# Depthwise-convolution taps moved between VectorE and GpSimd in a two-layer hybrid transformer kernel

## Chip, cores and metric

One Trainium2 chip, all 8 cores. Each core computes one sequence of the batch and nothing is exchanged between cores. The metric is device time in microseconds (us) of the slowest core. Short names of the engines: PE (TensorE), DVE (VectorE), ACT (ScalarE), POOL (GpSimd), SP (SyncE).

## What is computed

The reference runs two layers over x of shape (8, 2048, 1024); the middle of a layer, cut to what matters here:

```python
x = x + 0.5 * swiglu(rms_norm(x, ffn1_norm[l]), ffn1_w1[l], ffn1_w2[l])
# hybrid mixer on h = rms_norm(x, mix_norm[l])
proj = h @ w_in + b_in                       # parts pa, pb, pc, pg
xa = causal_depthwise_conv(pa[..., :512], lru_conv_w, lru_conv_b)          # 4 taps
y_a = (rg_lru(xa, ...) * gelu(pa[..., 512:])) @ lru_w_out
y_b = mla_branch(cq, ckv, kpe, positions, ...)                             # causal attention, 8 heads
c = pc[..., :512] * sigmoid(pc[..., 512:])
c = causal_depthwise_conv(c, dw_w, dw_b)                                   # 31 taps, 512 channels
y_c = silu(layer_norm(c, ln_g, ln_b)) @ w_pw + b_pw
merged = gates[0] * y_a + gates[1] * y_b + gates[2] * y_c
x = x + merged @ w_out
x = x + 0.5 * swiglu(rms_norm(x, ffn2_norm[l]), ffn2_w1[l], ffn2_w2[l])
```

Two names recur below. A **tap** is one term of the 31-tap convolution on a tile of 128 channels and 512 positions: multiply the shifted input by a weight per channel, add to the sum. A tile needs 31 of them, a chunk of 512 positions has 4 tiles, so 124.

## The kernel before

Activations lie with channels on the 128 partitions and 512 positions along the free axis. A layer has three parts: feed-forward 1, the mixer over four chunks of 512 positions (tg 0 to 3), feed-forward 2. Each engine has its own program, a list of instructions in the order in which the code is written, with counted semaphores between engines. Nothing reorders them at run time, so the place of a call in `pe_...`, `act_...`, `dve_...` and `pool_program` is its place in the queue of that engine.

The mixer runs as: `..._first` (projections, LRU, keys, values, queries of chunk 0), then for each chunk `..._attend` (attention) and `..._tail` (gates and output projections of the three branches, with the projections and the LRU of the next chunk n between them, then `w_out`, then the next chunk's queries).

- **Taps.** `dve_taps` is a generator of single taps: tiles 0 and 1 by turns, then tiles 2 and 3 by turns (`acc[0]` and `acc[1]` hold the sums in float32; tap 30 writes the bfloat16 result into `cc`). `some_taps(n)` takes the next n from it and queues them on DVE at that place. A tap is one SCALAR_TENSOR_TENSOR of line 1318 with two float32 inputs in SBUF (`cb` and `acc`). The taps of a chunk start in the tail of the chunk before (20 of them), go on between the heads of attention (`per` = 3, 6, 9, 11 for tg 0 to 3), then between the steps of its own tail, and `some_taps(124)` queues what is left.
- **Attention.** Each head has 2tg+2 score tiles. PE makes scores and value products, ACT the exponentials and the reciprocal of the sums (lines 1066 and 1056), DVE multiplies the head's result (line 1478, one instruction a head, behind that head's taps). The result's PSUM bank and the reciprocal's tile are reused, so a head's product has to be made before ACT and PE get through the next head or the one after.
- **Layer norm of the convolution.** PE sums `cc` over channels (line 750) once all four tiles are done; this comes in the tail after the next chunk's keys and values. ACT then squares the tiles (line 806), behind its exponentials for the next chunk's LRU, and PE sums the squares (line 493).
- **The next chunk's first pieces in the tail.** After four steps of branch b, DVE takes `dve_kpe` (line 1333), `dve_xa` (line 1415), `dve_lat_sums` (line 1347).
- **POOL** issues every weight load (line 289) into a ring of four buffers: load n waits until the last user of load n-4 is done. It also copies keys (line 303, 64x4096) and the convolution's halo of 30 columns (line 330).
- **Scratch.** `tin[l][0]` and `tin[l][1]` are two float32 tiles used for the input of the 4-tap convolution, `tin[l][0]` also in `dve_lat_sums`.

## Time and profile before

| | us |
|---|---|
| Median of 3 runs | 3837.21 (3835.11 to 3837.25) |
| The profiled execution, its own time | 3841.5 |
| Its span, slowest core (core 3) | 3840.0 |
| Spans of the 8 cores | 3812.5 to 3840.0 |
| Busy in the span: PE | 3305.0 (86%) |
| DVE | 1880.6 (49%) |
| ACT | 1347.9 (35%) |
| POOL | 390.6 (10%) |
| Share of the chain that ended last: PE / DVE / ACT / issue | 69% / 10% / 6% / 12% |

Busy shares are means over stages that have different limits. The stages of layer 0, from the timeline of PE (first score product to last value product for attention): first chunk to 609.5, attention of chunks 0 to 3 at 609.5 to 629.0, 841.0 to 876.8, 1066.7 to 1117.9 and 1296.1 to 1360.8, each followed by its tail. Layer 1 repeats this some 1884 us later, with attention stages of 19.4, 36.4, 52.2 and 67.2 us.

### The profile page before, as it was taken

The page shows a single profiled execution, that of the slowest core. Times are in us where ns is not written, and L with a number is a line of the kernel's source. Part 1 is how long each engine was busy: PE and PEld are TensorE (multiplying, and loading weights), DVE is VectorE, ACT ScalarE, POOL GpSimd, SP SyncE. Part 2 cuts the span into 40 slices and gives each one's busy share as a digit, 9 for nine tenths or more (in the row PEclk, how much of TensorE's full clock was granted, in tenths as well). Part 3 has the DMA queues.
Part 4 walks back from the last instruction along what each step waited for, and adds up shares of the span by engine and source line. Part 5 has one row for each costly group of instructions (what it writes and reads, how often), then busy time and mean ns, then how long its engine had stood idle before and what let it go on. Part 6 is the DMA issues. An engine that isn't in the chain of part 4 may idle for free.

```text
span 3840.0 us, 45792 instructions; the slowest of 8 cores (3812.5 to 3840.0 us)
## 1 busy us (share of the span) xinstructions
PE 3305.0 (86%) x14920; PEld 1445.4 (38%) x14920; DVE 1880.6 (49%) x2904; ACT 1347.9 (35%) x2091; POOL 390.6 (10%) x693
## 2 busy tenths in 40 slices
PE   6999986488687899999999999684868878999998
PEld 2444432133232334444444444231323323444443
DVE  4221228777786882121211322568878669622213
ACT  2111135355564661111111111553645557311111
POOL 0000010111101010000000001110011110100000
...
DMA packets 108757, 344.61 MB, mean 90 GB/s; under 512 B 11760, under 2 KB 12016, under 8 KB 106480
## 3 DMA queue, kind: packets, MB, share of 16 engines
...
q8 instruction: 128, 2.10, 0.2%
q14 instruction: 101, 0.83, 0.1%
...
## 4 chain that ended last, share of the span: by engine, by line
PE 69%; issue 12%; DVE 10%; ACT 6%; DMA 3%; DVEq 0%; POOL 0%; ACTq 0%; SPq 0%; POOLq 0%
PE ps L469 48%; PE ps L553 16%; DVE acc L1318 3%; PE ps L690 2%; PE ps L671 2%; ACT pt L1066 1%; PE ps L525 1%; DMA wp<-wgb 1%; DVE x L1195 1%; DVE g L1502 1%; DMA wp<-winC 1%; ACT pt L806 1%; DMA x<-xT 1%; DVE cb L1549 0%; ACT x L987 0%
## 5 line engine op out<-in xcount | busy, mean ns | idle before, releaser
L469 PE MATMUL ps<-arena,wp 128*128 128x512 bf16 x6080 | 1327.4, 380 | 3.6 <-DVE arena L1195 3.6
L469 PEld LDWEIGHTS ps<-arena,wp 128*128 128x128 bf16 x6080 | 595.6, 98 | 723.3 <-issue 9.4
L1220 DVE TENSOR_TENSOR arena<-g,ps 128x512 bf16<-128x512 f32 x352 | 242.1, 688 | 930.2 <-PE ps L469 908.4
L1318 DVE SCALAR_TENSOR_TENSOR acc<-cb,svecs,acc 128x512 f32<-128x512 f32 x928 | 634.5, 743 | 0.8
L553 PE MATMUL ps<-arena,wp 128*128 128x512 bf16 x2816 | 621.9, 383 | 0.0
L848 ACT ACTIVATE g<-ps 128x512 f32<-128x512 f32 x352 | 210.2, 597 | 972.6 <-PE ps L469 972.5
L469 PE MATMUL ps<-x,wp 128*128 128x512 bf16 (+1 forms) x1536 | 380.3, 393 | 46.3 <-DVE x L1195 19.2
L469 PE MATMUL ps<-hm,wp 128*128 128x512 bf16 (+1 forms) x1472 | 365.4, 402 | 50.1 <-DMA wp<-wl 13.5
L553 PEld LDWEIGHTS ps<-arena,wp 128*128 128x128 bf16 x2816 | 277.2, 99 | 338.5 <-issue 12.6
L1232 DVE SCALAR_TENSOR_TENSOR x<-ps,x 128x512 f32<-128x512 f32 x128 | 88.4, 690 | 450.9 <-PE ps L553 450.9
L1066 ACT ACTIVATE pt<-ps 128x1024 bf16<-128x1024 f32 x320 | 260.9, 909 | 9.5 <-PE ps L671 6.7
L469 PEld LDWEIGHTS ps<-x,wp 128*128 128x128 bf16 (+1 forms) x1536 | 153.2, 101 | 249.0 <-issue 87.7
L469 PEld LDWEIGHTS ps<-hm,wp 128*128 128x128 bf16 (+1 forms) x1472 | 149.2, 103 | 248.7 <-issue 99.6
L690 PE MATMUL ps<-pt,arena 128*128 128x512 bf16 (+3 forms) x640 | 175.2, 356 | 75.6 <-ACT pt L1066 71.9
L1085 ACT ACTIVATE g<-ps,svecs 128x512 f32<-128x512 f32 x192 | 130.0, 686 | 245.9 <-PE ps L469 241.9
L806 ACT ACTIVATE pt<-x 128x512 bf16<-128x512 f32 x264 | 148.2, 618 | 176.2 <-PE ps L525 103.7
L289 POOL DMA_DIRECT2D wp<-wgb x192 | 101.3, 528 | 1067.4 <-PE ps L469 1066.7
L469 PE MATMUL ps<-mo,wp 128*128 128x512 bf16 x704 | 183.9, 390 | 25.1 <-DVE cc L1377 21.3
L289 POOL DMA_DIRECT2D wp<-w_a x152 | 80.5, 530 | 870.6 <-PE ps L469 600.2
L289 POOL DMA_DIRECT2D wp<-w_b x152 | 80.2, 528 | 859.0 <-PE ps L469 572.8
L750 PE MATMUL ps<-cc,ones_bf 128*128 128x512 bf16 x32 | 11.2, 430 | 128.3 <-DVE cc L1318 125.0
L525 PE MATMUL ps<-pt,ones_bf 128*128 128x512 bf16 x224 | 73.0, 405 | 54.7 <-ACT pt L806 50.5
...
## 6 DMA issues: line engine op xcount, KB each, us to landing
...
```

The costliest lines, as they stand in the source:

```text
L289: G.e.dma_start(out=dst, in_=src).then_inc(*self.w[n % 4].up(name, 16))
L469: mm = P.e.matmul(ps[0:M, :], lhsT=lhs[k], rhs=rhs[k], start=(k == 0), stop=(k == n - 1))
L525: P.e.matmul(self.psum[b], lhsT=self.ones_bf[:, :], rhs=self.sq[n % 4], start=(k == 0), stop=(k == 7)).then_inc(*s.p_sq.up((nid, tg, k)))
L553: mm = P.e.matmul(self.psum[banks[tc]], lhsT=wv[:, i, :], rhs=self.mid[:, f, tc * TC:(tc + 1) * TC], start=(f == 0), stop=(f == NFC - 1))
L690: mm = P.e.matmul(pO[:, q0:512], lhsT=self.V[:, kb, h // 2, 64 * (h % 2):64 * (h % 2) + 128], rhs=self.pt[t][:, col:col + 512 - q0], start ...
L806: A.e.activation(out=self.sq[n % 4], in_=src, func=AF.Square).then_inc(*s.a_sq.up(label))
L848: A.e.activation(out=self.g[n % 3][:, :], in_=self.psum[self.bank[(F, f, tc, "g")]], func=AF.Silu).then_inc(*s.a_sg.up((F, f, tc)))
L1066: A.e.activation(out=self.pt[n % 3][:, 0:w], in_=self.pair[n % 3][:, 0:w], func=AF.Exp, scale=SCALE).then_inc(*s.a_pt.up((c, h, i)))
L1085: A.e.activation(out=self.g[i % 3][:, :], in_=self.ps((c, "g", br, o)), func=AF.Sigmoid, bias=self.vcol(l, "b_G", br * 8 + o)).then_inc(*s ...
L1220: V.e.tensor_tensor(out=self.mid[:, f, tc * TC:(tc + 1) * TC], in0=self.g[n % 3][:, :], in1=self.psum[self.bank[(F, f, tc, "u")]], op=ALU. ...
L1232: V.e.scalar_tensor_tensor(out=xo, in0=self.psum[self.bank[(F, o, tc)]], scalar=0.5, in1=xo, op0=ALU.mult, op1=ALU.add).then_inc(*s.v_x.up ...
L1318: V.e.scalar_tensor_tensor(out=(self.cc[:, j, :] if tap == 30 else acc[:, 0:TC]), in0=cb[:, tap:tap + TC], scalar=self.vcol(l, "dw_w", 31 ...
```

## The change

1. POOL makes the first 10, 16, 20 or 24 taps (tg 0 to 3) of tile 3 of each chunk. It does so after it has issued the first four gate weights of the chunk, which waits for the last query product, so beside attention; the other weight loads of the tail stand behind. POOL has no multiply-add form here, so a tap is a product into `tin[l][0]` (TENSOR_SCALAR) and an addition into `tin[l][1]` (TENSOR_TENSOR), each waiting for the one before. DVE takes POOL's sum over with one addition of the bias into `acc[1]` in the place of tile 3's tap 0, waits there for POOL's last tap, and skips tile 3's taps below that number.
2. `some_taps` has other counts in the tail: 3 for 2 between the steps of branch a, 14 ahead of `dve_kpe`, 3 after it and 3 after `dve_xa`, 2 for 3 in the second half of branch b, and, of the next chunk's, 4 for 2 between the steps of branch c and 6 for 4 behind them (30 ahead of attention for 20).
3. The first chunk of a layer: PE makes the LRU gates and tiles 2 and 3 of branch a, then keys and values, and only then all four convolution inputs; loads, ACT and DVE follow that order. ACT makes the exponentials of tiles 0 and 1 ahead of keys and values. DVE takes 4 taps for 8 at its first place.

```diff
+POOL_TAPS = (10, 16, 20, 24)
...
-            for part in ("lat", ("A", 0), ("A", 1), ("C", 0), ("C", 1), ("A", 2), ("A", 3), "kv", ("C", 2), ("C", 3), "q"):
+            for part in ("lat", ("A", 0), ("A", 1), ("A", 2), ("A", 3), "kv", ("C", 0), ("C", 1), ("C", 2), ("C", 3), "q"):
...
+            def first_taps(c):
+
+                part, total = self.tin[l][0][:, 0:TC], self.tin[l][1][:, 0:TC]
+                G.wait_ge(s.v_c, (c, 3))
+                G.wait_ge(s.v_lru, (c, 3, "xa"))
+                for tap in range(POOL_TAPS[c[1]]):
+                    out = total if tap == 0 else part
+                    G.wait_ge(*G.mine)
+                    G.e.tensor_scalar(out=out, in0=self.cb[3][:, tap:tap + TC], scalar1=self.vcol(l, "dw_w", 93 + tap), scalar2=None,
+                                      op0=ALU.mult).then_inc(*s.g_tap.up((c, tap, "product")))
+                    if tap > 0:
+                        G.wait_ge(s.g_tap, (c, tap, "product"))
+                        G.e.tensor_tensor(out=total, in0=total, in1=part, op=ALU.add).then_inc(*s.g_tap.up((c, tap)))
+
             for tg in range(NTC):
                 c, nx = (l, tg), (l, tg + 1)
+                upto(("gb", c, 0, 3))
+                first_taps(c)
                 if tg + 1 < NTC:
                     upto(("gb", c, 1, 5))
                     keys(nx)
...
             A.wait_ge(s.v_lru, ((l, tg - 1), j + 2, "xa"))
+            A.wait_ge(s.v_conv, ((l, tg - 1), 3, POOL_TAPS[tg - 1] - 1))
...
         self.act_table(A, AF.Gelu_apprx_tanh)
-        self.act_gelu(A, c, (0, 1))
-        self.act_conv_in(A, c, 0)
         self.act_cast(A, c, 0)
         self.act_cast(A, c, 1)
-        self.act_conv_in(A, c, 1)
+        self.act_gelu(A, c, (0, 1))
         self.act_xa_in(A, c, 2)
         self.act_xa_in(A, c, 3)
         self.act_tanh(A, c, (0, 1))
+        self.act_exps(A, c, (0, 1))
         self.act_kv(A, c)
+        self.act_table(A, AF.Gelu_apprx_tanh)
+        self.act_conv_in(A, c, 0)
+        self.act_conv_in(A, c, 1)
+        self.act_cast(A, c, 2)
+        self.act_cast(A, c, 3)
         self.act_conv_in(A, c, 2)
         self.act_conv_in(A, c, 3)
-        self.act_exps(A, c, (0, 1))
-        self.act_cast(A, c, 2)
-        self.act_cast(A, c, 3)
-        self.act_pair_1(A, c)
+        self.act_gelu(A, c, (2, 3))
+        self.act_tanh(A, c, (2, 3))
+        self.act_exps(A, c, (2, 3))
...
+                else:
+
+                    V.wait_ge(s.g_tap, (c, POOL_TAPS[tg] - 1))
+                    V.e.tensor_scalar(out=self.acc[1][:, 0:TC], in0=self.tin[l][1][:, 0:TC], scalar1=self.vcol(l, "dw_b", 3), scalar2=None,
+                                      op0=ALU.add).then_inc(*s.v_conv.up((c, 3, POOL_TAPS[tg] - 1)))
                 yield
             for tap in range(1, 31):
                 for j in js:
+                    if j == 3 and tap < POOL_TAPS[tg]:
+                        continue
...
             if o == 6:
                 next(steps)
             else:
-                self.some_taps(2)
+                self.some_taps(3)
...
         if n is not None:
+            self.some_taps(14)
             self.dve_kpe(V, n)
+            self.some_taps(3)
             self.dve_xa(V, n, (0, 1))
+            self.some_taps(3)
             self.dve_lat_sums(V, n)
         else:
             next(steps)
         for o in range(4, 8):
-            self.some_taps(3)
+            self.some_taps(2)
             add_b(o, 1)
...
             if o >= 4:
-                self.some_taps(2)
-        self.some_taps(4)
+                self.some_taps(4)
+        self.some_taps(6)
         self.dve_ix(V, n, (2, 3))
```

How the instructions stand in the queues, at three places. In these rows L1318 and L1346 are the tap of before and of after, L1478 and L1504 the product of a head, L1308 and L1329 tap 0 of a tile, L469 and L488 the matrix products.

**DVE and POOL, attention of chunk 1.** DVE before, the fifth to the last head:

```order
306 L1318 SCALAR_TENSOR_TENSOR acc<-cb,svecs,acc 128x512 x6
307 L1478 TENSOR_TENSOR mo<-ps,g 64x512
308 L1318 SCALAR_TENSOR_TENSOR acc<-cb,svecs,acc 128x512 x6
309 L1478 TENSOR_TENSOR mo<-ps,g 64x512
310 L1318 SCALAR_TENSOR_TENSOR acc<-cb,svecs,acc 128x512 x4
311 L1318 SCALAR_TENSOR_TENSOR cc<-cb,svecs,acc 128x512 x2
312 L1478 TENSOR_TENSOR mo<-ps,g 64x512
313 L1308 TENSOR_SCALAR acc<-cb,svecs 128x512 x2
314 L1318 SCALAR_TENSOR_TENSOR acc<-cb,svecs,acc 128x512 x4
315 L1478 TENSOR_TENSOR mo<-ps,g 64x512
```

DVE after, the fourth to the sixth head:

```order
310 L1346 SCALAR_TENSOR_TENSOR acc<-cb,svecs,acc 128x512 x6
311 L1504 TENSOR_TENSOR mo<-ps,g 64x512
312 L1346 SCALAR_TENSOR_TENSOR acc<-cb,svecs,acc 128x512 x6
313 L1504 TENSOR_TENSOR mo<-ps,g 64x512
314 L1346 SCALAR_TENSOR_TENSOR cc<-cb,svecs,acc 128x512 x2
315 L1329 TENSOR_SCALAR acc<-cb,svecs 128x512
316 L1334 TENSOR_SCALAR acc<-x,svecs 128x512
317 L1346 SCALAR_TENSOR_TENSOR acc<-cb,svecs,acc 128x512 x2
318 L1504 TENSOR_TENSOR mo<-ps,g 64x512
319 L1346 SCALAR_TENSOR_TENSOR acc<-cb,svecs,acc 128x512 x6
```

POOL after, ahead of and in the same attention (L332 the product, L336 the addition, L292 the weight loads):

```order
65 L292 DMA wp<-wq 128x1536 x2
66 L292 DMA wp<-wgb 128x1536 x4
67 L332 TENSOR_SCALAR x<-cb,svecs 128x512 x2
68 L336 TENSOR_TENSOR x<-x 128x512
69 L332 TENSOR_SCALAR x<-cb,svecs 128x512
70 L336 TENSOR_TENSOR x<-x 128x512
71 L332 TENSOR_SCALAR x<-cb,svecs 128x512
```

L1334 is the takeover of POOL's sum: it stands ahead of the product of the sixth head, and all DVE work of the last three heads stands behind it. POOL has 16 products and 15 additions in that chunk.

**PE, first chunk of layer 0.** Before, from the sums of squares to the queries (`mo,gw` are the LRU gates, `hm,wp` projections, `q,wp` and `wp,q` keys and values, `mo,wp` queries):

```order
21 L493 MATMUL ps<-pt,ones_bf 128x512 x5
22 L469 MATMUL ps<-hm,wp 128x512 x32
23 L469 MATMUL ps<-mo,gw 128x512 x4
24 L469 MATMUL ps<-hm,wp 128x512 x32
25 L469 MATMUL ps<-q,wp 128x512 x8
26 L469 MATMUL ps<-wp,q 128x512 x8
27 L469 MATMUL ps<-hm,wp 128x512 x32
28 L469 MATMUL ps<-mo,gw 128x512 x4
29 L469 MATMUL ps<-mo,wp 128x512 x24
```

After:

```order
21 L512 MATMUL ps<-pt,ones_bf 128x512 x5
22 L488 MATMUL ps<-mo,gw 128x512 x4
23 L488 MATMUL ps<-hm,wp 128x512 x32
24 L488 MATMUL ps<-q,wp 128x512 x8
25 L488 MATMUL ps<-wp,q 128x512 x8
26 L488 MATMUL ps<-hm,wp 128x512 x64
27 L488 MATMUL ps<-mo,gw 128x512 x4
28 L488 MATMUL ps<-mo,wp 128x512 x24
```

The first pair of gates stands directly behind the sums of squares, and the 64 products of the convolution's input stand together behind keys and values.

**DVE, end of the tail of chunk 0.** Before, the last two steps of branch c (L1569, L1572) and the next chunk's taps up to `dve_ix` (L1434):

```order
271 L1318 SCALAR_TENSOR_TENSOR acc<-cb,svecs,acc 128x512 x2
272 L1569 SCALAR_TENSOR_TENSOR g<-ps,svecs,g 128x512
273 L1572 TENSOR_TENSOR arena<-arena,g 128x512
274 L1318 SCALAR_TENSOR_TENSOR acc<-cb,svecs,acc 128x512 x6
275 L1434 SCALAR_TENSOR_TENSOR x<-x 128x512 x2
```

After, with the same steps as L1598, L1601 and L1460:

```order
277 L1346 SCALAR_TENSOR_TENSOR acc<-cb,svecs,acc 128x512 x4
278 L1598 SCALAR_TENSOR_TENSOR g<-ps,svecs,g 128x512
279 L1601 TENSOR_TENSOR arena<-arena,g 128x512
280 L1346 SCALAR_TENSOR_TENSOR acc<-cb,svecs,acc 128x512 x10
281 L1460 SCALAR_TENSOR_TENSOR x<-x 128x512 x2
```

Six more taps stand ahead of `dve_ix`, and with it ahead of the additions to x and the queries.

## Rows read from the trace of the kernel before

**Rows 1.** Waits, whole span: engine and line, whom for, total us, times, longest us.

```profile
PE ps L750 <- DVE cc L1318: 125.0, 4, 40.5
```

**Rows 2.** Timeline of PE: start, us, instruction, count, [idle before <-releaser].

```profile
769.76 1.25 PE L750 MATMUL ps<-cc,ones_bf 128*128 128x512 bf16 x2 [40.54 <-DVE cc L1318]
...
954.10 0.61 PE L469 MATMUL ps<-mo,gw 128*128 128x512 bf16 x2 [1.45 <-DVE g L1502]
957.95 0.59 PE L469 MATMUL ps<-mo,gw 128*128 128x512 bf16 x1 [3.24 <-DVE g L1502]
...
974.89 0.59 PE L750 MATMUL ps<-cc,ones_bf 128*128 128x512 bf16 x2 [0.75 <-ACT arena L1007]
...
1009.65 2.92 PE L469 MATMUL ps<-cc,wp 128*128 128x512 bf16 x12 [1.77 <-ACT cc L1128]
...
1217.36 1.02 PE L750 MATMUL ps<-cc,ones_bf 128*128 128x512 bf16 x4 [0.75 <-ACT arena L1007]
...
1242.13 2.92 PE L469 MATMUL ps<-cc,wp 128*128 128x512 bf16 x12 [3.11 <-ACT cc L1128]
```

**Rows 3.** Timeline of DVE in the tail of chunk 0.

```profile
644.33 0.69 DVE L1492 TENSOR_TENSOR arena<-g,ps 128x512 f32<-128x512 f32 x1 [1.83 <-PE ps L469]
...
686.17 0.74 DVE L1333 SCALAR_TENSOR_TENSOR x<-ps,svecs,x 32x512 f32<-32x512 f32 x1 [12.78 <-PE ps L469]
...
694.79 0.55 DVE L1415 TENSOR_SCALAR x<-x,svecs 128x512 f32<-128x512 f32 x1 [5.53 <-ACT x L918]
```

**Rows 4.** The page's group of taps; timeline of DVE, attention of chunk 1.

```profile
L1318 DVE SCALAR_TENSOR_TENSOR acc<-cb,svecs,acc 128x512 f32<-128x512 f32 x928 | 634.5, 743 | 0.8
...
850.43 0.68 DVE L1478 TENSOR_TENSOR mo<-ps,g 64x512 bf16<-64x512 f32 x1 [3.17 <-ACT g L1056]
851.04 4.05 DVE L1318 SCALAR_TENSOR_TENSOR acc<-cb,svecs,acc 128x512 f32<-128x512 f32 x6
855.12 0.69 DVE L1478 TENSOR_TENSOR mo<-ps,g 64x512 bf16<-64x512 f32 x1
```

**Rows 5.** Windows, attention of chunks 2, 3: stretch, us, busy by engine, clock, DMA.

```profile
1066.70:1118.00 51.30, 41.74 (x219) 18.04 (x220) 49.28 (x78) 48.43 (x62) 0.53 (x1) 0.97 0.28 83
1296.00:1361.00 65.00, 55.33 (x284) 22.67 (x284) 62.70 (x98) 62.96 (x78) 0.53 (x1) 1.00 0.14 42
```

**Rows 6.** POOL: one group, one line (min/median/max ns), timeline, DVE beside it.

```profile
L303 POOL CAST arena<-x 64x4096 bf16<-64x4096 f32 x8 | 28.8, 3597 | 49.2 <-DVE x L1340 49.2
...
L330 POOL COPY cb<-cb x24: 208/209/4978, 729.0 to 3103.8; 128x30 f32<-128x30 f32 x24
...
728.99 1.34 POOL L330 COPY cb<-cb 128x30 f32<-128x30 f32 x2
...
1217.72 1.22 POOL L330 COPY cb<-cb 128x30 f32<-128x30 f32 x4
...
2860.02 5.32 POOL L330 COPY cb<-cb 128x30 f32<-128x30 f32 x2
...
2858.89 6.05 DVE L1318 SCALAR_TENSOR_TENSOR acc<-cb,svecs,acc 128x512 f32<-128x512 f32 x9
```

**Rows 7.** Timeline of DVE and PE ahead of the attention of chunk 1.

```profile
818.27 4.06 DVE L1318 SCALAR_TENSOR_TENSOR acc<-cb,svecs,acc 128x512 f32<-128x512 f32 x6
...
841.02 0.38 PE L671 MATMUL ps<-cc,arena 128*128 128x512 bf16 x1 [1.64 <-DVE q L1377]
```

**Rows 8.** Timeline of PE, ACT and DVE in the first chunk of layer 0.

```profile
590.21 1.86 PE L469 MATMUL ps<-mo,gw 128*128 128x512 bf16 x4 [18.11 <-ACT mo L927]
...
606.95 2.72 PE L469 MATMUL ps<-mo,wp 128*128 128x512 bf16 x6 [9.37 <-DVE cc L1377]
...
561.22 4.91 ACT L1007 ACTIVATE arena<-ps 64x512 bf16<-64x512 f32 x8
...
579.88 1.30 DVE L1442 TENSOR_TENSOR x<-x 128x512 f32<-128x512 f32 x2 [6.14 <-ACT x L993]
...
606.14 2.45 DVE L1377 TENSOR_TENSOR cc<-ps,x 128x512 bf16<-128x512 f32 x4
```

More of the change, by code:

```diff
@@ L93 @@
 DVE_SEMS = "v_h v_mid v_x v_set v_lru v_rope v_lat v_kpe v_kv v_c v_conv v_q v_ln v_ot v_mg v_xm v_fin".split()
-POOL_SEMS = "g_set g_kpe g_halo".split()
+POOL_SEMS = "g_set g_kpe g_halo g_tap".split()
 DMA_SEMS = "d_ident d_mask d_glob d_gw d_out d_rope d_ropew w0 w1 w2 w3 d_vecs0 d_vecs1 d_x0 d_x1 d_x2 d_x3 d_x4 d_x5 d_x6 d_x7 d_p0 d_p1 d_xs d_xl0 d_xl1".split()
@@ L637, in pe_first @@
         self.pe_lat_ss(P, c)
-        for j in range(2):
-            self.pe_conv_v(P, c, j)
-            self.pe_conv_g(P, c, j)
         self.pe_gates(P, c, 0)
@@ L645, in pe_first @@
         self.pe_kv(P, c)
-        for j in range(2, 4):
+        for j in range(4):
             self.pe_conv_v(P, c, j)
@@ L1307, in dve_taps @@
                     V.wait_ge(s.v_conv, (c, j - 2))
-                V.e.tensor_scalar(out=self.acc[j % 2][:, 0:TC], in0=self.cb[j][:, 0:TC], scalar1=self.vcol(l, "dw_w", 31 * j),
-                                  scalar2=self.vcol(l, "dw_b", j), op0=ALU.mult, op1=ALU.add).then_inc(*s.v_conv.up((c, j, 0)))
+                if j < 3:
+                    V.e.tensor_scalar(out=self.acc[j % 2][:, 0:TC], in0=self.cb[j][:, 0:TC], scalar1=self.vcol(l, "dw_w", 31 * j),
+                                      scalar2=self.vcol(l, "dw_b", j), op0=ALU.mult, op1=ALU.add).then_inc(*s.v_conv.up((c, j, 0)))
+                else:
+                    V.wait_ge(s.g_tap, (c, POOL_TAPS[tg] - 1))
+                    V.e.tensor_scalar(out=self.acc[1][:, 0:TC], in0=self.tin[l][1][:, 0:TC], scalar1=self.vcol(l, "dw_b", 3), scalar2=None,
+                                      op0=ALU.add).then_inc(*s.v_conv.up((c, 3, POOL_TAPS[tg] - 1)))
                 yield
@@ L1384, in dve_first @@
         self.dve_lat(V, c)
-        self.dve_conv_in(V, c, 0)
-        self.dve_conv_in(V, c, 1)
         self.dve_ix(V, c, (0, 1))
-        self.dve_conv_in(V, c, 2)
-        self.dve_conv_in(V, c, 3)
         self.dve_u(V, c, (0, 1))
@@ L1393, in dve_first @@
         self.dve_xa(V, c, (2, 3))
+        for j in range(4):
+            self.dve_conv_in(V, c, j)
         self.taps = self.dve_taps(V, c)
-        self.some_taps(8)
+        self.some_taps(4)
         self.dve_ix(V, c, (2, 3))
@@ L1595, in dve_tail @@
             if o >= 4:
-                self.some_taps(2)
-        self.some_taps(4)
+                self.some_taps(4)
+        self.some_taps(6)
         self.dve_ix(V, n, (2, 3))
@@ L1641, in build @@
              self.v_q, self.v_ln, self.v_ot, self.v_mg, self.v_xm, self.v_fin) = (sems[n] for n in DVE_SEMS)
-            self.g_set, self.g_kpe, self.g_halo = (sems[n] for n in POOL_SEMS)
+            self.g_set, self.g_kpe, self.g_halo, self.g_tap = (sems[n] for n in POOL_SEMS)
             (self.d_ident, self.d_mask, self.d_glob, self.d_gw, self.d_out, self.d_rope, self.d_ropew) = (sems[n] for n in DMA_SEMS[:7])
```

## Prediction, written before the changed kernel was run

> **What bounds the kernel now.** I read the waits of the whole span first. PE waits 125.0 us for the last convolution tile, in four waits of up to 40.5 us [rows 1]. That is what the change is after. The timeline of PE then tells where these waits are: 40.5 us in the tail of chunk 0, the rest (22 each) in that of chunk 1, none in chunks 2 and 3, and layer 1 repeats it [rows 2]. Next comes what stands behind such a wait. From the first layer-norm product to the first product on `cc` PE needs 34.8 us in chunk 1 (974.9 to 1009.7) and 24.8 in chunk 2, where DVE is not waited for [rows 2]. So with all taps on time chunk 1 gains 10.0 us and not 22, because ACT's work for the next chunk is next. Third, attention: DVE goes through a head's taps and its product without idle time in chunk 1, 4.05 and 0.69 us of a head of 4.7 [rows 4], and is busy for 49.3 of 51.3 us in chunk 2 and 62.7 of 65.0 in chunk 3 [rows 5]. Attention has no room on DVE: what delays a tap there delays the head.
>
> A tap lasts 0.74 us and costs DVE 0.66 in a run of taps ((4.05 - 0.74) / 5) [rows 4].
>
> **The sum, for one layer, doubled at the end.**
>
> *First chunk.* PE waits 18.1 us for the casts of tiles 2 and 3, which follow DVE's work on tiles 0 and 1, and 9.4 us for DVE's first query product [rows 8]. ACT's exponentials for tiles 0 and 1 stand behind keys and values, which ACT takes up at 561.2, and DVE gets them at 579.9. Moved ahead, they come some 12 us sooner. Against it, the gates now wait for casts where PE had convolution products to make (about 4 us), keys and values (7 us of ACT) come behind the exponentials, and all four convolution inputs stand ahead of the last gates. Following the chain by these durations, DVE's queries start at about 596 instead of 606.1. I take -10, between -3 and -16. PE's own load waits stay.
>
> *Chunk 0, attention to layer norm.* DVE is late here whatever PE does, so DVE's own line counts. POOL's ten taps take nine off DVE: -6.0. Four taps fewer were made ahead: +2.7. Taps now fill idle time: one more in each of seven gaps of branch a, of 0.6 to 1.8 us like that at 644.3 (-4.5); 14 taps, 9.3 us, in the 12.8 us ahead of `dve_kpe`; 3 in the 5.5 us behind it (-2.0) [rows 3]. Together -15.8. The new order then costs nothing, since PE still waits at the layer norm. Blocking by POOL (below): +7.7. Sum -11.4.
>
> *Handing over to chunks 1, 2 and 3.* From 816.8 to the queries DVE has no idle time, and PE waits for its queries at 841.0 [rows 7]. Ten more taps stand in this stretch; four fall into idle time, six do not: +4.0 for each of three chunks, +12.0.
>
> *What a POOL tap costs.* No row has these operations on POOL. A copy of 30 columns takes 0.208 us alone and a cast of 4096 takes 3.60 [rows 6], so 0.83 ns a column and 0.18 us fixed: 0.61 us for the product. For the addition the ends are 0.61 (second input free) and 1.04 us (both inputs one after the other); I take 1.04: copy and cast show one column per step for one input, and no row shows POOL reading two at once. Between two copies that wait for each other lie 0.13 us ((1.22 - 4 x 0.208) / 3). A tap is 1.91 us, so POOL alone needs 17.9, 29.4, 37.0 and 44.7 us.
>
> *Blocking.* The copy takes 0.21 us at its median but up to 4.98 us, and this one began at 2860.0 inside nine back-to-back taps of DVE that ended at 2864.9, as did the copy [rows 6]. So a POOL instruction that reads SBUF does not run beside a tap. The other direction, DVE waiting for POOL, no row shows, since a 30-column copy holds nothing for long. Its ends are 0 and the whole POOL instruction (1.65 us a tap). I take the time per column (0.43 and 0.85 us) less 0.13 us, my allowance for the part of its 0.66 us in which a DVE tap does not read: 0.30 for the product and 0.72 for the addition, 1.02 us per POOL tap. That follows the copy, the nearest row, which is kept out for whole instructions.
> The Trainium skill, SBUF — State Buffer, "Who interferes with whom", states this as a lock held for a whole instruction by VectorE (two SBUF inputs) or a GpSimd instruction that reads SBUF, the second to come waiting. The copy agrees for one side. By it the taps moved are not free for DVE; without it the sum would be that of the first rival.
> GPSIMD Engine Reference of the Trainium skill, "Performance versus the Vector engine", gives 4497 ns for an addition of 2048 float32 columns, thus an estimate of 1.2 us for 512; with it the sum would be about +60 us in place of +31.
>
> *Chunk 1.* POOL finishes about when DVE comes to the takeover (33 taps and five products: 28.5 us alone, 39 with blocking). Fourteen taps meet DVE's taps: +14.3, less the 3.2 us for which DVE was idle at 850.4 [rows 4]: +11.1. The tail gains 10.0 at the layer norm. Only 31 taps are left for it, gone before branch b's second half, so PE's waits of 1.45 and 3.24 us for DVE there go too [rows 2]: -4.7. Sum -3.6.
>
> *Chunk 2.* DVE comes to the takeover after 33 taps and three products, 25.6 us, or 41 with 15 blocked taps (+15.3). POOL has made some 17 of 20 by then, and DVE waits 5.3 us more, with the heads' products behind it. Less 2.0 us of idle [rows 5] this is +18.6. The tail gains the same 4.7 and nothing at the layer norm. Sum +13.9.
>
> *Chunk 3.* The same 41 us, then 6.8 POOL taps of 1.91 us alone: 13 us. DVE is 28.3 us late, but has 71 taps in this stage and not 88 (-11.2) and 2.3 us of idle time [rows 5]. Sum +14.8; its tail waits for no tap.
>
> -10.0 - 11.4 + 12.0 - 3.6 + 13.9 + 14.8 = +15.7 a layer, +31.4 in all. POOL's loads are covered: each block of taps ends before attention does, and PE has four weights in hand. If that cover went, PE would wait at the fifth gate. The profiled execution took 3841.5 us, so 3872.9; against the median of 3837.2 it is **3868.6 us**.
>
> **Rivals.** (1) *DVE isn't held up.* Then only the takeover can stop it. Chunk 0 gives -19.1, chunk 1 -14.7, chunk 2 waits 11.4 us (37.0 - 25.6) and gives +4.7, chunk 3 19.1 - 13.5 = +5.6. With -10.0 and +12.0 that is -21.5 a layer: 3794 us. For it: the nine taps that kept the copy out went on at their own pace (6.05 us, 8 x 0.66 + 0.74) [rows 6]. Against it: the exclusion that this copy shows. An addition of 0.61 us with blocking (0.30 twice a tap, no wait at the takeover) lands close by, at 3804: -10.0 - 15.2 + 12.0 - 8.9 + 4.7 + 0.9 a layer. It is the case on the other side. The price decides: between 0.61 us (-33 us in all) and 1.04 us (+31) the sum crosses zero where POOL's addition takes 0.83 us and blocks accordingly.
> (2) *POOL starves.* If each POOL instruction waits like the 4.98 us copy, POOL works only in DVE's gaps. DVE runs freely to the takeover and then waits for nearly all of POOL's work: 22.7 us in chunk 1, 31 in chunk 2, 27 net in chunk 3. -10.0 - 19.1 + 12.0 + 8.0 + 26.3 + 27.0 = +44 a layer: 3925 us, and the weights of chunk 0's tail come late behind POOL's taps. Against it: two copies beside running taps, at 729.0, took 1.34 us together, so each waited for one tap at most [rows 6].
> (3) *The gains cancel the losses*, with a price between (1) and the forecast: 3830 to 3845.
>
> **Chances.** Forecast (3845 to 3905) 0.49, rival 1 with its neighbour (3780 to 3830) 0.29, rival 2 (3905 to 3950) 0.12, rival 3 0.10. The range from 3795 to 3925 leaves out the lower half of rival 1 and the upper half of rival 2. A measurement of this kernel can tell about 0.2% from no change, so faster 0.29, same 0.10, slower 0.61.
>
> **What would show it.** In the profile after: taps of DVE (line 1346) that last well over 0.74 us in attention, POOL's additions near 1.0 us when DVE is idle; attention of chunks 1 to 3 about 48, 70 and 80 us long for 36, 51 and 65; DVE idle ahead of line 1334 in chunks 2 and 3 by 5 and 13 us and almost none in chunk 1; the layer-norm wait of chunk 0 near half of 40.5 and that of chunk 1 gone, with ACT's squares next; the first chunk 10 us shorter. The prediction is wrong if taps keep their 0.74 us, if attention keeps its length, or if the first chunk gains far more.

## Result and profile after

The changed kernel is slower: 4019.2 and 4019.45 us, 1.048 [1.045, 1.051] times the time before. The forecast was 3868.6 us, within 3795 to 3925; +31 us was expected and +182 came. (Times here and below are those of executions in which no die ran at a lower clock than the other.) The profiled execution took 4019.45 us, its span is 4017.9 us (core 5).

Stages of layer 0, read from the timeline of PE: the start and length of each attention, and the way from one attention's start to the next. The lengths run to the end of the last value product of the last head; the ends given for the kernel before, and with them its lengths of 19.5, 35.8, 51.2 and 64.7 us, leave out its last 2 to 3 us. A layer ends with the attention of chunk 3, as its tail waits for no tap.

| us | before | after | difference | forecast (handing over included) |
|---|---|---|---|---|
| First chunk, to the attention of chunk 0 | 609.5 | 605.9 | -3.6 | -10.0 |
| Chunk 0 (attention, then tail) | 231.5 (22.4) | 219.7 (25.0) | -11.8 | -7.4 |
| Chunk 1 | 225.7 (39.0) | 238.4 (63.0) | +12.7 | +0.4 |
| Chunk 2 | 229.4 (53.5) | 270.6 (92.0) | +41.2 | +17.9 |
| Chunk 3, attention alone | 67.0 | 119.6 | +52.6 | +14.8 |

The sum is +91.1 us against +15.7. Layer 1, read in the same way, gives +83.2 (attention of 25.0, 62.6, 91.3 and 120.7 us for 22.6, 39.6, 54.5 and 69.5). Nearly all of the miss is in the attention of chunks 1 to 3. The first row needs care, as PE comes to this chunk's projections at 521.5 for 517.8, before anything that the change touches; from there to PE's last wait for a query it takes 81.9 us for 89.2, which is 7.3 less.

Waits of the whole span, after; the columns are those of [rows 1]:

```profile
PE ps L706 <- DVE mo L1504: 238.8, 31, 49.4
DVE acc L1334 <- POOL x L336: 181.2, 6, 48.8
```

The four layer-norm waits of [rows 1], 125.0 us, have become two of 22.0. In their place PE now waits 238.8 us for heads' products (L1504), where before it waited 2.6 us in all, and DVE waits 181.2 us for POOL's last addition at the takeover (L1334), once in each of the chunks 1 to 3 of both layers. The layer-norm wait that is left, and PE's three waits in the first chunk, from the timeline of PE, after:

```profile
549.75 1.87 PE L488 MATMUL ps<-mo,gw 128*128 128x512 bf16 x4 [9.86 <-ACT mo L944]
570.29 1.01 PE L488 MATMUL ps<-wp,q 128*128 128x512 bf16 x2 [7.03 <-ACT arena L1024]
603.42 2.72 PE L488 MATMUL ps<-mo,wp 128*128 128x512 bf16 x6 [10.19 <-DVE cc L1405]
754.02 1.25 PE L766 MATMUL ps<-cc,ones_bf 128*128 128x512 bf16 x2 [21.99 <-DVE cc L1346]
```

Now POOL and DVE side by side in the attention of chunk 1. Timeline of POOL, after (start, us, instruction, count, [idle before <-releaser]):

```profile
853.95 1.30 POOL L336 TENSOR_TENSOR x<-x 128x512 f32<-128x512 f32 x1
855.42 1.81 POOL L332 TENSOR_SCALAR x<-cb,svecs 128x512 f32<-128x512 f32 x1 [0.17 <-POOL x L336]
857.37 1.30 POOL L336 TENSOR_TENSOR x<-x 128x512 f32<-128x512 f32 x1
...
865.67 1.56 POOL L332 TENSOR_SCALAR x<-cb,svecs 128x512 f32<-128x512 f32 x1 [0.17 <-POOL x L336]
867.38 1.26 POOL L336 TENSOR_TENSOR x<-x 128x512 f32<-128x512 f32 x1
868.81 1.56 POOL L332 TENSOR_SCALAR x<-cb,svecs 128x512 f32<-128x512 f32 x1 [0.17 <-POOL x L336]
```

Timeline of DVE, after, same stretch:

```profile
854.16 0.69 DVE L1504 TENSOR_TENSOR mo<-ps,g 64x512 bf16<-64x512 f32 x1
854.88 6.10 DVE L1346 SCALAR_TENSOR_TENSOR acc<-cb,svecs,acc 128x512 f32<-128x512 f32 x6
861.01 0.68 DVE L1504 TENSOR_TENSOR mo<-ps,g 64x512 bf16<-64x512 f32 x1
...
863.68 0.69 DVE L1329 TENSOR_SCALAR acc<-cb,svecs 128x512 f32<-128x512 f32 x1
881.31 0.49 DVE L1334 TENSOR_SCALAR acc<-x,svecs 128x512 f32<-128x512 f32 x1 [16.95 <-POOL x L336]
881.71 1.60 DVE L1346 SCALAR_TENSOR_TENSOR acc<-cb,svecs,acc 128x512 f32<-128x512 f32 x2
```

Three things are to be seen. First, while both work, a POOL tap takes 3.42 us (853.95 to 857.37, start to start), and six DVE taps take 6.10 us where they took 4.05 [rows 4]. A head lasts 6.85 us for 4.7; POOL makes two taps in it, so each costs DVE about 1.05 us. Second, from 864.4 on DVE stands still for 16.95 us at the takeover, and there POOL makes taps with nobody beside it: 3.14 us each (865.67 to 868.81). So POOL is slow by itself, and not mainly because DVE holds it up. The forecast had 1.91 us. Third, now and then it is POOL that is held up, and then DVE keeps its old pace; earlier in the same attention, POOL and then DVE:

```profile
836.63 4.89 POOL L336 TENSOR_TENSOR x<-x 128x512 f32<-128x512 f32 x1
```

```profile
836.35 4.05 DVE L1346 SCALAR_TENSOR_TENSOR acc<-cb,svecs,acc 128x512 f32<-128x512 f32 x6
```

The windows of the three attentions, after, each without its last 2 to 3 us; the columns are those of [rows 5] (stretch, length, busy time of PE, PEld, DVE, ACT, POOL, mean granted clock, DMA):

```profile
825.60:886.20 60.60, 31.13 (x156) 14.04 (x156) 40.60 (x51) 34.09 (x46) 50.83 (x31) 0.77 0.19 62
1064.00:1153.70 89.70, 46.48 (x219) 19.57 (x220) 61.01 (x74) 48.81 (x62) 60.15 (x40) 0.79 0.14 44
1334.60:1451.90 117.30, 57.97 (x283) 24.13 (x284) 68.07 (x86) 63.08 (x78) 76.21 (x48) 0.78 0.07 22
```

In chunk 3 DVE has 12 instructions fewer than in [rows 5] (86 for 98) and is busy longer (68.07 us for 62.70): moving work off the engine made it busier. The rest of its stretch is the wait. The granted clock of PE, 1.00 of full speed (2.4 GHz) in chunk 3 before, is 0.78 as a mean now that PE idles for half of the stretch, and the same matrix products take 57.97 us for 55.33.

The takeover in chunk 3 and what follows, timeline of DVE, after:

```profile
1418.38 0.49 DVE L1334 TENSOR_SCALAR acc<-x,svecs 128x512 f32<-128x512 f32 x1 [45.41 <-POOL x L336]
...
1427.98 9.31 DVE L1346 SCALAR_TENSOR_TENSOR acc<-cb,svecs,acc 128x512 f32<-128x512 f32 x11
```

The wait is 45.4 us long. Eleven of the taps behind it, now with tile 2 alone since tile 3's are skipped, step by (9.31 - 0.74) / 10 = 0.86 us; with two tiles by turns the step was 0.66 [rows 4]. POOL is done by then, so this is not blocking: in the kernel each tap waits for the one before it in the same sum. A skipped tap of tile 3 so saves 2 x 0.66 - 0.86 = 0.46 us and not 0.66, as two taps by turns become one alone.

### The profile page after: what moved, and what is told of

Same layout as the page of the kernel before. It is cut to its first block, busy times and chain, and to the rows that moved or that the text cites. A ratio compares the mean times of both kernels' runs of the same rounds, so it can differ in the third digit from the quotient of the medians.

```text
span 4017.9 us, 46090 instructions; the slowest of 8 cores (3996.5 to 4017.9 us)
## 1 busy us (share of the span) xinstructions
PE 3334.4 (83%) x14920; PEld 1451.9 (36%) x14920; DVE 1886.2 (47%) x2772; ACT 1347.4 (34%) x2091; POOL 827.5 (21%) x965
## 4 chain that ended last, share of the span: by engine, by line
PE 62%; POOL 11%; DVE 10%; issue 10%; ACT 4%; DMA 2%; DVEq 0%; POOLq 0%; ACTq 0%; SPq 0%
PE ps L488 45%; PE ps L572 15%; POOL x L332 6%; POOL x L336 5%; DVE acc L1346 4%; DMA wp<-wgb 1%; PE ps L544 1%; DVE x L1215 1%; DVE g L1528 1%; DMA x<-xT 1%; ACT pt L822 1%; DVE cb L1578 0%; DVE x L1606 0%; ACT x L1004 0%; DMA wp<-winC 0%
## 5 line engine op out<-in xcount | busy, mean ns | idle before, releaser
L488 PE MATMUL ps<-arena,wp 128*128 128x512 bf16 x6080 | 1334.5, 381 | 4.6 <-DVE arena L1215 4.6
L488 PEld LDWEIGHTS ps<-arena,wp 128*128 128x128 bf16 x6080 | 597.2, 98 | 729.3 <-issue 19.3
L1346 DVE SCALAR_TENSOR_TENSOR acc<-cb,svecs,acc 128x512 f32<-128x512 f32 x796 | 626.8, 835 | 14.0 <-DVE acc L1346 1.4
L488 PE MATMUL ps<-x,wp 128*128 128x512 bf16 (+1 forms) x1536 | 380.7, 393 | 56.2 <-DVE arena L1601 20.4
L706 PE MATMUL ps<-pt,arena 128*128 128x512 bf16 (+3 forms) x640 | 185.9, 376 | 286.3 <-DVE mo L1504 238.8
L488 PE MATMUL ps<-hm,wp 128*128 128x512 bf16 (+1 forms) x1472 | 369.6, 405 | 50.6 <-DMA wp<-wl 14.4
L572 PEld LDWEIGHTS ps<-arena,wp 128*128 128x128 bf16 x2816 | 276.9, 98 | 337.3 <-issue 10.2
L292 POOL DMA_DIRECT2D wp<-wgb x192 | 102.0, 532 | 795.7 <-PE ps L488 793.2
L292 POOL DMA_DIRECT2D wp<-w_a x152 | 80.2, 528 | 874.2 <-PE ps L488 602.0
L292 POOL DMA_DIRECT2D wp<-w_b x152 | 80.2, 528 | 857.2 <-PE ps L488 574.5
L332 POOL TENSOR_SCALAR x<-cb,svecs 128x512 f32<-128x512 f32 x140 | 249.1, 1779 | 23.2 <-POOL x L336 21.5
L488 PEld LDWEIGHTS ps<-x,wp 128*128 128x128 bf16 (+1 forms) x1536 | 152.6, 101 | 258.5 <-issue 97.3
L488 PEld LDWEIGHTS ps<-hm,wp 128*128 128x128 bf16 (+1 forms) x1472 | 150.0, 103 | 255.0 <-issue 108.5
L488 PE MATMUL ps<-mo,wp 128*128 128x512 bf16 x704 | 186.7, 391 | 36.0 <-DVE cc L1405 22.6
L336 POOL TENSOR_TENSOR x<-x 128x512 f32<-128x512 f32 x132 | 192.7, 1460 | 20.2 <-POOL x L332 0.9
```

The lines of the kernel that those rows point to most:

```text
L292: G.e.dma_start(out=dst, in_=src).then_inc(*self.w[n % 4].up(name, 16))
L332: G.e.tensor_scalar(out=out, in0=self.cb[3][:, tap:tap + TC], scalar1=self.vcol(l, "dw_w", 93 + tap), scalar2=None, op0=ALU.mult).then_inc ...
L336: G.e.tensor_tensor(out=total, in0=total, in1=part, op=ALU.add).then_inc(*s.g_tap.up((c, tap)))
L488: mm = P.e.matmul(ps[0:M, :], lhsT=lhs[k], rhs=rhs[k], start=(k == 0), stop=(k == n - 1))
L572: mm = P.e.matmul(self.psum[banks[tc]], lhsT=wv[:, i, :], rhs=self.mid[:, f, tc * TC:(tc + 1) * TC], start=(f == 0), stop=(f == NFC - 1))
L706: mm = P.e.matmul(pO[:, q0:512], lhsT=self.V[:, kb, h // 2, 64 * (h % 2):64 * (h % 2) + 128], rhs=self.pt[t][:, col:col + 512 - q0], start ...
```

## Experiments

The forecast's theory: a POOL tap holds DVE up by about 1 us and POOL is as fast as priced. After the result two causes were left for +182: POOL's own slowness, which shows as the wait at the takeover, or more blocking than forecast. The other parts (counts, first chunk) had to be weighed too. The edits below are against the changed kernel, except where another is named, and are cut to what matters.

**No taps on POOL: parts 2 and 3 of the change alone.** DVE makes all taps.

```diff
-                first_taps(c)
...
-            A.wait_ge(s.v_conv, ((l, tg - 1), 3, POOL_TAPS[tg - 1] - 1))
...
-                if j < 3:
+                if j < 4:
...
-                    if j == 3 and tap < POOL_TAPS[tg]:
-                        continue
```

> Changes 2 and 3 alone (counts of taps, first chunk); VectorE makes all 124 taps of a chunk and GpSimd none. Theory A (the loss is POOL's part of the change: its taps are far slower than the takeover allows): the loss of 4.8% is gone and the rest of the change gains some, about 3810 us, ratio to before 0.99 to 1.00; attention keeps its length before (19.5, 36, 51, 65 us). Theory B (the new counts and orders cost by themselves, the queries of chunks 1 to 3 coming late): 3860 us or more, ratio above 1.005.

Measured: 3782 to 3787 us, 0.986 [0.984, 0.988]. The first chunk came at 604.0 (-5.5), and the ways from attention to attention are 222.7, 214.6 and 226.0 us, that is -8.8, -11.1 and -3.4 against before. The forecast's terms without POOL were -9.1 (+2.7 - 15.8 + 4.0), -10.7 (-14.7 + 4.0) and -0.7. Attention keeps its length, as expected (22.2, 39.7, 53.4 and 67.0 us); the gain is larger than expected. So these two parts are a gain of 54 us, and the taps on POOL alone turn it into a loss of 182: they cost 236 us.

**The takeover at the end.** In chunks 1 to 3 DVE starts tile 3 at tap 16, 20 or 24 by itself and adds POOL's sum after its last tap, in the tail (in chunk 3 still ahead of the last two heads' products); chunk 0 as before.

```diff
...
-                    V.wait_ge(s.g_tap, (c, POOL_TAPS[tg] - 1))
-                    V.e.tensor_scalar(out=self.acc[1][:, 0:TC], in0=self.tin[l][1][:, 0:TC], scalar1=self.vcol(l, "dw_b", 3), scalar2=None,
-                                      op0=ALU.add).then_inc(*s.v_conv.up((c, 3, POOL_TAPS[tg] - 1)))
+                    first = POOL_TAPS[tg]
+                    V.e.tensor_scalar(out=self.acc[1][:, 0:TC], in0=self.cb[3][:, first:first + TC], scalar1=self.vcol(l, "dw_w", 93 + first),
+                                      scalar2=self.vcol(l, "dw_b", 3), op0=ALU.mult, op1=ALU.add).then_inc(*s.v_conv.up((c, 3, first)))
...
+        if tg > 0:
+            V.wait_ge(s.v_conv, (c, 3, 30))
+            V.wait_ge(s.g_tap, (c, POOL_TAPS[tg] - 1))
+            V.e.tensor_tensor(out=self.cc[:, 3, :], in0=self.acc[1][:, 0:TC], in1=self.tin[l][1][:, 0:TC], op=ALU.add).then_inc(*s.v_conv.up((c, 3)))
```

> As the changed kernel, but in chunks 1 to 3 VectorE starts tile 3 with its own first tap and adds POOL's sum at the end of the tile, so that no product of a head stands behind POOL's last tap. Theory A (waits of 181 us at the takeover are the loss, blocking is the smaller part): most of the wait goes, some blocking comes for it because POOL now runs beside taps all along, about 3900 us (3870 to 3930). Theory C (VectorE and GpSimd keep each other out and this is the loss, wherever the wait stands): within 30 us of the changed kernel's 4019.

Measured: 3897 to 3899 us, 1.016 [1.014, 1.018]. As expected. DVE's wait for POOL's last addition is gone in chunks 1 and 2, and 8.2 us of it are left in chunk 3 of each layer, 16.3 for 181.2 in all. PE's wait for heads' products is 89.7 us for 238.8 (waits, this kernel: engine, line, whom for, total, times, longest):

```profile
PE ps L706 <- DVE mo L1514: 89.7, 31, 5.6
```

So 121 of the 236 us go with the place of the takeover. The longest wait is now 5.6 us, a head at a time, and not 49.4. What is left, 115 us over the kernel without POOL's taps, has another cause.

**POOL's taps made, and used by nobody.** POOL makes all its 140 taps as in the changed kernel. DVE makes all 124 of a chunk too, waits for none of them, and uses its own; POOL's sum goes nowhere.

```diff
...
-            A.wait_ge(s.v_conv, ((l, tg - 1), 3, POOL_TAPS[tg - 1] - 1))
+            A.wait_ge(s.g_tap, ((l, tg - 1), POOL_TAPS[tg - 1] - 1))
...
-                if j < 3:
+                if j < 4:
...
-                    if j == 3 and tap < POOL_TAPS[tg]:
-                        continue
```

> GpSimd makes the same 70 taps a layer as in the changed kernel, but VectorE makes all of its own taps too and waits for none of POOL's; compared with e1 this is the price of running them side by side. Theory A: each POOL tap holds VectorE up by some 0.9 us where it meets taps (read from the changed kernel: 6 taps of VectorE in 6.1 us for 4.05, at 3.43 us per POOL tap), 50 to 60 of 70 meet some: 30 to 50 us a layer above e1, 3880 to 3910 us. Theory D (no blocking, the taps' longer duration in the profile costs nothing): as e1 within 10 us.

Measured: 3926 to 3930 us, 1.023 [1.022, 1.025], and 144 us above the kernel without POOL's taps, 72 a layer where 30 to 50 were expected. DVE's program is the same in both, so DVE being held up is the greater part of this, but not all: nothing holds the heads back until POOL is done, so in chunk 3 its taps end after attention, the gate weights stand behind them in POOL's queue, and PE waits for the weights at the fifth gate. First without POOL's taps, then with them (waits of the whole span):

```profile
PE ps L487 <- DMA wp<-wgb: 17.6, 9, 3.5
```

```profile
PE ps L489 <- DMA wp<-wgb: 37.1, 13, 9.2
```

That is 19 of the 144 us. What DVE loses stands in its taps; again without, then with POOL's taps (page's group: instructions, total us, mean ns, idle before):

```profile
L1342 DVE SCALAR_TENSOR_TENSOR acc<-cb,svecs,acc 128x512 f32<-128x512 f32 x928 | 646.7, 758 | 0.9
```

```profile
L1345 DVE SCALAR_TENSOR_TENSOR acc<-cb,svecs,acc 128x512 f32<-128x512 f32 x928 | 771.4, 891 | 0.9
```

133 ns more for each of 928 taps is 123 us, and the 32 last taps of a tile (968 ns for 744) add 7: DVE's taps are 130 us longer in all, 0.93 a POOL tap. A tap that POOL takes over saves DVE 0.66 us at most, 0.46 where tile 2 goes on alone, and costs it 0.93: where DVE has no idle time the move loses even if POOL is done in time.

**Fewer taps, so that POOL is done in time.**

```diff
-POOL_TAPS = (10, 16, 20, 24)
+POOL_TAPS = (10, 7, 7, 7)
```

> The changed kernel with 10, 7, 7, 7 taps on POOL for 10, 16, 20, 24. Theory A: seven taps of 3.4 us are done in 24 us, ahead of the takeover at 28 to 33 us of attention, so the waits of 181 us are gone and only about 0.9 us of blocking against 0.66 us saved per tap is left: near e1, 3820 to 3850 us. Theory C: half of the loss stays, above 3900.

Measured: 3814 to 3817 us, 0.994 [0.992, 0.996], a little under what was expected. DVE has no wait at the takeover, yet the kernel is 31 us slower than with no tap on POOL. As an estimate from the rows above, 62 POOL taps cost DVE 62 x 0.93 = 58 us, and the 54 taps that DVE skips save it 25 us (at 0.46) to 36 (at 0.66): 22 to 33 us. So seven taps, done in time, already lose in chunks 1 to 3; that no other number would gain there follows from the price, and no run shows it.

**What the operations cost on POOL.** In the kernel before, POOL makes seven operations four times over in the last feed-forward, where DVE makes no taps. Their output is not used. The edit is against the kernel before.

```diff
+        for _ in range(4):
+            G.wait_ge(*G.mine)
+            G.e.tensor_scalar(out=o[:, 0:512], in0=b[:, 0:512], scalar1=w, scalar2=None, op0=ALU.mult).then_inc(*s.g_set.up())
+            G.wait_ge(*G.mine)
+            G.e.tensor_scalar(out=o[:, 0:512], in0=b[:, 0:512], scalar1=0.5, scalar2=None, op0=ALU.mult).then_inc(*s.g_set.up())
...
+            G.e.tensor_tensor(out=o[:, 0:512], in0=b[:, 0:512], in1=w.broadcast_to([128, 512]), op=ALU.mult).then_inc(*s.g_set.up())
```

> The kernel before, with single GpSimd operations added behind its last weight load, where VectorE reads PSUM and no tap runs: product by a column of weights (512 and 256 wide), product by a constant, addition (512 and 256), copy, and a product as TENSOR_TENSOR with the weight column repeated. The outputs of these go nowhere. Theory E (the product's 1.56 us is the instruction's own price, not waiting): 1.56 us with a column of weights here too, some 2.7 ns a column by the two widths against the 0.83 ns of the copy; addition 1.26 us. Theory F (the weight as a column is what costs): product by a constant near 0.6 us. Theory G (both are waiting for VectorE): 0.61 and 1.04 us as predicted.

Groups of POOL in that stretch (total us, mean ns, idle before): L341 is the product by a weight per channel, L343 by a constant, L345 the first with 256 columns, L347 and L349 the addition, L351 a copy, L353 the product as TENSOR_TENSOR against the weight repeated along the row.

```profile
L341 POOL TENSOR_SCALAR acc<-cb,svecs 128x512 f32<-128x512 f32 x4 | 6.5, 1627 | 0.5 <-POOL acc L353 0.5
L343 POOL TENSOR_SCALAR acc<-cb 128x512 f32<-128x512 f32 x4 | 6.0, 1495 | 0.6 <-POOL acc L341 0.6
L347 POOL TENSOR_TENSOR acc<-cb 128x512 f32<-128x512 f32 x4 | 5.1, 1265 | 0.6
L353 POOL TENSOR_TENSOR acc<-cb,svecs 128x512 f32<-128x512 f32 x4 | 4.7, 1168 | 0.6
L345 POOL TENSOR_SCALAR acc<-cb,svecs 128x256 f32<-128x256 f32 x4 | 3.7, 930 | 0.7 <-POOL acc L343 0.7
L349 POOL TENSOR_TENSOR acc<-cb 128x256 f32<-128x256 f32 x4 | 2.9, 724 | 0.6
L351 POOL COPY acc<-cb 128x512 f32<-128x512 f32 x4 | 2.7, 678 | 0.5
```

The copy takes 0.678 us, close to the 0.61 that the forecast took for one input. The product, one input too, takes 1.63: 2.7 ns for each further column ((1627 - 930) / 256) where a copy of 30 and one of 512 columns differ by 0.98 ns a column. A constant in place of the weight hardly changes it. The addition takes 1.265 us (2.1 ns a column), 0.23 above the forecast. A tap as one instruction on POOL was not run.

**The first chunk alone** (part 3; counts of before, except DVE's first place, where part 3 takes 4 taps for 8).

```diff
...
-            self.some_taps(14)
             self.dve_kpe(V, n)
-            self.some_taps(3)
             self.dve_xa(V, n, (0, 1))
-            self.some_taps(3)
             self.dve_lat_sums(V, n)
...
-                self.some_taps(4)
-        self.some_taps(6)
+                self.some_taps(2)
+        self.some_taps(4)
```

> Change 3 alone: the first chunk rearranged, old counts of taps in the tail, no taps on GpSimd. Theory: attention of chunk 0 starts 5.5 us sooner in each layer as in e1 (604.0 for 609.5), with four taps fewer made; 3826 to 3832 us. The prediction took 10 us a layer, thus 3817.

Measured: 3829 to 3834 us, 0.997 [0.996, 0.999], at the upper end of what was expected. Attention of chunk 0 starts at 604.6, 4.9 us sooner, and its chunk is then 1.6 us longer, as four taps fewer were made ahead.

**The counts alone** (part 2; first chunk of before, all taps on DVE).

```diff
-            for part in ("lat", ("A", 0), ("A", 1), ("A", 2), ("A", 3), "kv", ("C", 0), ("C", 1), ("C", 2), ("C", 3), "q"):
+            for part in ("lat", ("A", 0), ("A", 1), ("C", 0), ("C", 1), ("A", 2), ("A", 3), "kv", ("C", 2), ("C", 3), "q"):
...
```

> Change 2 alone: the new counts of taps, the first chunk as before, no taps on GpSimd. Theory: the rest of e1's gain, 20 us a layer, nearly all in the tails of chunks 0 and 1 (9 and 11 us): 3795 us (3788 to 3803).

Measured: 3784.7 and 3787.0 us, with ways of 218.0, 215.2 and 226.6 us. That is the whole gain of parts 2 and 3 within 3 us, and more than expected: the gains do not add. With part 3 as well chunk 0 takes 222.7 us for 218.0, so its attention comes sooner and most of that is lost again in its tail. Part 1 alone wasn't tried: with the old counts the takeover of chunk 0 would stand behind `dve_xa` in DVE's queue, which waits through ACT for that same takeover.

**Better counts.** The kernel without POOL's taps, with eight taps fewer ahead of the next attention (22 for 30, not the 20 that the expectation names) and none ahead of `dve_lat_sums`.

```diff
...
             self.dve_xa(V, n, (0, 1))
-            self.some_taps(3)
             self.dve_lat_sums(V, n)
...
-                self.some_taps(4)
-        self.some_taps(6)
+                self.some_taps(4 if o < 6 else 2)
+        self.some_taps(2)
```

> e1 with the old counts ahead of the next chunk's queries (20 taps made ahead for 30) and no taps ahead of dve_lat_sums. Theory (six taps at the handover lie on VectorE's packed stretch and cost up to 4 us a chunk, the three ahead of dve_lat_sums 2 us in chunks 1 and 2): 3784 less 10 to 30 us, 3755 to 3775. Rival: the ten taps come back as a longer layer-norm wait in chunk 1, no gain against e1.

Measured: 3759.6 to 3763 us, 0.979 [0.977, 0.981], as expected: 22 us better than with the change's counts, and faster than both kernels. Chunks 0 and 1 of layer 0 are 5.8 and 2.8 us shorter, chunk 2 is 0.4 us longer. The forecast charged the handing over with +12.0 us a layer; taking it back gave 11. The layer-norm wait of chunk 0 stays:

```profile
PE ps L765 <- DVE cc L1342: 59.8, 2, 29.9
```

**A cheaper product on POOL.** The changed kernel, with the product in the form that took 1.17 us in the probe.

```diff
-                    G.e.tensor_scalar(out=out, in0=self.cb[3][:, tap:tap + TC], scalar1=self.vcol(l, "dw_w", 93 + tap), scalar2=None,
-                                      op0=ALU.mult).then_inc(*s.g_tap.up((c, tap, "product")))
+                    G.e.tensor_tensor(out=out, in0=self.cb[3][:, tap:tap + TC], in1=self.vcol(l, "dw_w", 93 + tap).broadcast_to([128, TC]),
+                                      op=ALU.mult).then_inc(*s.g_tap.up((c, tap, "product")))
```

> The changed kernel with POOL's product as TENSOR_TENSOR against the weight column repeated along the row, 1.17 us in e5 for the 1.56 to 1.63 of TENSOR_SCALAR. Theory A (the takeover waits are POOL's price times its taps): 0.4 to 0.5 us less for each of 16, 20 and 24 taps, all of it off the wait, 24 to 30 us a layer: 3960 to 3971 us. Theory C (blocking is the loss): no gain, as VectorE is then shut out for two two-input operations a tap; 4010 or more.

Measured: 3982 to 4000 us, 1.039 [1.030, 1.048]. The wait at the takeover fell from 181.2 to 34.6 us, and the time by 20 to 37 only. The waits, and the group of DVE's taps, of this kernel:

```profile
DVE acc L1334 <- POOL x L336: 34.6, 4, 13.5
```

```profile
L1346 DVE SCALAR_TENSOR_TENSOR acc<-cb,svecs,acc 128x512 f32<-128x512 f32 x796 | 728.3, 963 | 14.0 <-DVE acc L1346 1.4
```

In the changed kernel the same 796 taps take 835 ns each:

```profile
L1346 DVE SCALAR_TENSOR_TENSOR acc<-cb,svecs,acc 128x512 f32<-128x512 f32 x796 | 626.8, 835 | 14.0 <-DVE acc L1346 1.4
```

That is 102 us more on DVE (128 ns x 796), which returns most of what the wait gave. Part of it comes about because more of POOL's taps now run beside DVE's and fewer in its wait. The rest is a higher price, seen where both kernels have POOL beside DVE all along, in the attention of chunk 1; this kernel's DVE:

```profile
854.33 8.65 DVE L1346 SCALAR_TENSOR_TENSOR acc<-cb,svecs,acc 128x512 f32<-128x512 f32 x6
```

Six taps take 8.65 us, and POOL makes three taps in such a head: (8.65 - 4.05) / 3 = 1.5 us a POOL tap, for (6.10 - 4.05) / 2 = 1.0 in the changed kernel. So the product with two inputs blocks DVE for longer than the slower one with one input. The expectation's 3960 to 3971 us, made with the block left as it was, was missed, and so was its rival's 4010.

**POOL where DVE waits for PE anyway.** The kernel with better counts, with ten POOL taps in chunk 0 and none elsewhere.

```diff
-POOL_TAPS = (10, 16, 20, 24)
+POOL_TAPS = (10, 0, 0, 0)
...
```

> e8 with ten taps of tile 3 on GpSimd in chunk 0 alone, where there is no wait at the takeover and VectorE is what the layer norm waits for (29.8 us). Theory: nine taps of 0.66 us saved against some 5 us of blocking beside attention (28 taps of 0.93 for 0.74 us): 0 to -3 us a layer, 3754 to 3761. Rival: VectorE's taps of tile 2 alone, one after the other with a step of 0.85 for 0.66 us, take that back: 3760 to 3768.

Measured: 3753 to 3756 us, 0.977 [0.971, 0.983], as expected. The layer-norm wait of chunk 0 falls from 29.9 to 24.2 us. That agrees with the -6.0 us that nine taps less on DVE were to give there, but the two intervals overlap, so whether it beats the kernel with better counts stays open.

## Why the direction was right and the size wrong

- **What bounds the kernel: held.** Attention of chunks 1 to 3 has no room on DVE: with POOL's unused taps beside it, it takes 46.4, 68.9 and 76.5 us for 39.7, 53.4 and 67.0. At the layer norm of chunk 1 the taps' wait is gone.
- **Blocking: held, near in size.** 1.02 us per POOL tap was forecast; the taps that nobody used cost DVE 0.93 as a mean, and a head of chunk 1 gives 1.0. In chunk 0 it was less: the ten taps cost 4.5 us there (227.2 us with them, 222.7 without) for 7.7. The size is in part luck, as it was put together from 0.61 and 1.04 us less an allowance, and the product is not 0.61 us. The rival by which DVE isn't held up (3794 us) falls with it, and so does its neighbour. The Trainium skill, SBUF — State Buffer, "Who interferes with whom", says that a VectorE instruction with two SBUF inputs contends with a GpSimd instruction that reads SBUF; both directions show here, DVE's six taps at 6.10 us for 4.05 and POOL's product at 1.81 us for 1.56. That DVE is kept out for the whole instruction, as the prediction cites that section, does not show for these two: product and addition last 3.1 us together and cost DVE about 1. It does show for a cast. In the kernel without POOL's taps three DVE taps, which take 2.07 us elsewhere, meet the cast of the keys (line 306 there); POOL, then DVE:

```profile
683.97 4.05 POOL L306 CAST arena<-x 64x4096 bf16<-64x4096 f32 x1 [2.33 <-DVE x L1364]
```

```profile
683.81 5.42 DVE L1342 SCALAR_TENSOR_TENSOR acc<-cb,svecs,acc 128x512 f32<-128x512 f32 x3
```
- **"What a POOL tap costs" failed, and it carries nearly all of the miss.** The step took the product from the copy and the cast: 0.61 us, with no upper end. It is 1.56 to 1.63 alone and 1.81 beside taps; the addition is 1.27 to 1.30 for 1.04, and each pause 0.14 to 0.17 for 0.13. A tap is 3.14 us alone and 3.43 beside DVE's, and not 1.91. Put into the forecast's own working (DVE at the takeover after 39, 41 and 41 us, POOL at 3.43 us a tap until then and 3.14 after), 16, 20 and 24 taps give waits of 14, 25 and 38 us; measured were 16.9, 26.7 and 45.4, with single POOL instructions that were held up on top. Forecast were 0, 5.3 and 13, so 71 us were missing in layer 0, of the 75 between +15.7 and +91.1. (The 17 of 20 taps that the forecast has POOL make in 41 us are 2.4 us each, a pace beside taps for which it gives no working.) The addition had two ends, the product had one, and the range was closed on the side where the error was: a copy is the nearest row, but it does no arithmetic, and no row showed POOL doing any.
- The GPSIMD Engine Reference of the Trainium skill, "Performance versus the Vector engine", whose figure gave 1.2 us for the addition, is borne out by 1.265. The +60 us that followed fell short too, since it kept the product at 0.61.
- **POOL starves: fell as the rule, seen at times.** Had POOL waited like the 4.98 us copy, DVE's taps would have kept their pace. But single additions did take up to 8.65 us (line 336, min/median/max ns, after):

```profile
L336 POOL TENSOR_TENSOR x<-x x132: 1260/1300/8650, 611.3 to 3389.8; 128x512 f32<-128x512 f32 x132
```

  That rival's time of 3925 was the nearest to the result, for another reason: it too has DVE wait for POOL at the takeover.
- **Chunk 0: held** (-11.8 for -7.4; the wait 22.0 us, near half of 40.5). **Counts in chunk 1: held** by the run without POOL's taps (-11.1 for -10.7); chunk 2 gained 3.4 for 0.7. **Handing over: not shown by itself.** It was +4.0 for each of three chunks, and the better counts, which also leave out the three taps ahead of `dve_lat_sums`, took 11 a layer back; but in layer 0 that came as 5.8, 2.8 and -0.4. **The weights: nearly held.** POOL's taps of chunk 0 end 12 us behind its attention (643.3 and 630.9), and PE waits 1.8 us at the fifth gate. In chunk 3 of the run with unused taps that wait is 8.2 us, at the gate that the forecast names for it.
- **First chunk: a gain, but by another way.** -7.3 for -10, over the stretch that the change touches. The waits of 18.1 and 9.4 us [rows 8] became three of 9.9, 7.0 and 10.2: for the cast ahead of the gates, for the values that come behind the exponentials, and still for DVE's queries. That is no less in sum (27.1 for 27.5). The first two were weighed (4 us and 7 us of ACT) but not carried on to DVE's queries, which were put at 596 and came at 603. What went is PE's wait for the convolution's input weights, which the forecast had stay ("PE's own load waits stay"); timeline of PE, before:

```profile
542.25 9.61 PE L469 MATMUL ps<-hm,wp 128*128 128x512 bf16 x32 [5.99 <-DMA wp<-winC]
```

  After, these products come later and do not wait for their weights. So the size here is near by luck.
- **Not foreseen:** tile 2's taps alone step by 0.86 us for 0.66. The chain of tap after tap was hidden while two tiles took turns; skipping one of them showed it.
